# Around the second block's ends: the values' halves, the last two rows and the last additions in another order

**Profile.** How to read it: one execution, slowest core, us unless ns; L and a number is a source line. 1 busy time by engine, 2 the same in 40 slices (tenths; PEclk the granted TensorE clock), 3 DMA queues, 4 the chain that set the end, 5 groups by cost and what they waited for, 6 DMA issues and landing times.

```text
span 3221.4 us, 36265 instructions
## 1 busy us (share of the span) xinstructions
PE 2989.7 (93%) x13572; PEld 2007.5 (62%) x13572; DVE 2074.9 (64%) x4762; ACT 641.3 (20%) x1596; POOL 620.7 (19%) x558
## 2 busy tenths in 40 slices
PE   8999999999999999999998888888989988888877
PEld 8958997895986898797685333333448543333322
DVE  7744532776764533476475877777757487777775
ACT  1113121111102223021252111111125321111110
POOL 0010000101001000100012444334421144444442
PEclk9999999999999999999999999999999999999999
DMA  6443323454453323456237999999983599999998
GB/s 232 173 161 131 105 92 131 170 184 157 174 182 143 130 79 111 143 198 242 104 111 274 422 421 418 418 409 417 420 346 125 217 416 421 421 418 414 411 421 349
DMA packets 114943, 830.46 MB, mean 258 GB/s; under 512 B 12880, under 2 KB 13136, under 8 KB 14160
## 3 DMA queue, kind: packets, MB, share of 16 engines
q0 software_dynamic: 73728, 536.90, 40.3%
q1 hardware_dynamic: 39456, 281.29, 24.2%
q10 hardware_dynamic: 1584, 9.95, 0.8%
HBM read 827.05 MB, written 1.05 MB: 257 GB/s over the span
## 4 chain that ended last, share of the span: by engine, by line
PE 63%; DMA 23%; DVE 8%; issue 5%; ACT 1%; POOL 1%; POOLq 0%; DVEq 0%; SPq 0%; ACTq 0%
DMA arena<-table_uv,idx 23%; PE bank L473 11%; PE bank L535 8%; PE bank L2458 8%; PE bank L379 6%; PE bank L711 5%; PE bank L460 4%; PE bank L947 3%; PE bank L2145 3%; PE bank L2330 2%; PE bank L406 2%; DVE arena L3084 1%; DVE arena L2821 1%; PE bank L609 1%; DVE diag L3092 1%
## 5 line engine op out<-in xcount | busy, mean ns | idle before, releaser
L2458 PE MATMUL bank<-arena,diag 128*128 128x512 f32 x2048 | 1014.6, 621 | 191.9 <-DVE diag L3092 184.9
L2458 PEld LDWEIGHTS bank<-arena,diag 128*128 128x128 f32 x2048 | 359.5, 191 | 722.8 <-DVE diag L3092 460.7
L3084 DVE CUSTOM_DVE_ANT_0 arena<-arena 128x1024 f32<-128x1024 f32 x512 | 625.5, 1222 | 256.2 <-DMA arena<-table_uv,idx 253.2
L3169 POOL DMA_INDIRECT arena<-table_uv,idx x512 | 543.5, 1061 | 927.5 <-PE bank L2458 710.9
L2698 ACT ACTIVATE dots<-dots 128x1 f32<-128x1 f32 x512 | 103.9, 203 | 1089.4 <-DVE dots L3084 1089.0
L1824 POOL TENSOR_TENSOR x_tok<-arena,ktail 128x1024 f32<-128x1024 f32 (+1 forms) x12 | 27.8, 2313 | 1513.7 <-ACT arena L976 1513.7
L460 PE MATMUL bank<-x,ring 128*128 128x128 f32 x1408 | 173.8, 278 | 12.9 <-DMA ring<-stream 12.9
L3092 DVE TENSOR_SCALAR diag<-cst,dots,soft 128x128 f32<-128x128 f32 x512 | 175.9, 344 | 0.0
L460 PEld LDWEIGHTS bank<-x,ring 128*128 128x128 f32 x1408 | 166.7, 194 | 14.1 <-issue 9.4
L711 PE MATMUL bank<-x,ring 128*128 128x256 f32 x768 | 173.1, 379 | 0.0
L379 PE MATMUL bank<-x,ring 128*128 128x256 f32 x768 | 170.5, 384 | 0.0
(11 more groups left out here) (651 smaller groups left out, 4321.6 us busy)
## 6 DMA issues: line engine op xcount, KB each, us to landing
ring<-stream SPq DMA_DIRECT2D x258, 1024.0 KB, 4.8
arena<-table_uv,idx POOLq DMA_INDIRECT x512, 13.0
ktail<-ln_rows ACTq DMA_DIRECT2D x6, 1024.0 KB, 4.8
arena<-mem_rows SPq DMA_DIRECT2D x2, 1024.0 KB, 10.6
arena<-stream SPq DMA_DIRECT2D x2, 1024.0 KB, 7.3
sq<-keys ACTq DMA_DIRECT2D x2, 1024.0 KB, 4.7
cst<-consts SPq DMA_DIRECT2D x1, 1547.0 KB, 8.0
cst<-consts SPq DMA_DIRECT2D x1, 1089.0 KB, 14.8
```

The costliest lines, as they stand in the source:

```text
L2458: last = mm(bank[4 + 2 * tt + half][:, :], diag[:, n % DIAGS, :], row_slot(n)[:, D + 512 * half:D + 512 * half + 512], start=(h == 0 and k ...
L3084: v.tensor_tensor_reduce(u, u, tok[:, tt, :], 1.0, 0.0, ALU.mult, ALU.add, dots[:, tt, k:k + 1]).then_inc(u_used.sem, 1)
L3169: g.indirect_dma_start(out=row_slot(n), out_offset=None, in_=peer_uv, in_offset=bass.IndirectOffsetOnAxis(ap=idx[:, h % 2, tt, k:k + 1], a ...
```

**Old kernel.**

| | before |
|---|---|
| time, median of 3 runs | 3222.66 us (3221.55 to 3223.17) |
| the profiled execution: time | 3223.21 us |
| the profiled execution: span | 3221.4 us |
| granted TensorE clock, mean | 0.99 |
| busy PE / VectorE / ScalarE / GpSimd | 93% / 64% / 20% / 19% |
| chain that ended last, by engine | PE 63%, DMA 23%, DVE 8%, issue 5% |

**Computes.**

```python
def second_block(x, mem, ...):
    for l in range(DEPTH):                      # 2 layers
        xn = rmsnorm(x, norm_mix[l])
        proj = xn @ w_in[l]                     # 1024 -> 10 groups of 256
        ...                                     # pool, conv, diff attention, short conv
        y_mem = memory_attention(u_mem, mem, mem_norm[l], w_mem_kv[l], mem_qk_norm[l])
        ...
        x = x + cat @ w_out[l]
        x = x + peer_ffn(rmsnorm(x, norm_ffn[l]), peer_wq[l], peer_subkeys[l], peer_u[l], peer_v[l])
    return x

def memory_attention(u, mem, mem_g, w_kv, qk_g):
    kv = rmsnorm(mem, mem_g) @ w_kv             # keys and values of the 256 memory rows
    k, v = jnp.split(kv, 2, axis=-1)
    ...

def peer_ffn(xn, wq, subkeys, u_tab, v_tab):
    ...                                         # 8 heads choose 16 rows each for every token
    def chunk(args):
        ic, gc, xc = args
        act = jax.nn.gelu(jnp.einsum('ckd,cd->ck', u_tab[ic], xc), approximate=False)
        return jnp.einsum('ck,ckd->cd', (gc * act).astype(v_tab.dtype), v_tab[ic])
    ...
```

**Modification.** It has three parts. In the first layer's start, the turning of tile 0 moves between the two halves of the memory's values, and queries and keys are made tile by tile as in the second layer, with the turning of tile 1 in the middle of the keys of tile 0; ScalarE copies the values before it takes tile 1 by channel. In both layers row 510 is weighed right after its product and row 509's weighing, ahead of the product of row 511. In both layers the addition of tile 1's first half waits for the last matmul of that half alone, by a semaphore of its own.

```diff
@@ signals
         x_done = sig("x_done", 4)
+        last_half = sig("last_half", 1)
@@ tensor, start of a layer
                 if l == 0:
                     pe.wait_ge(memg_ready.sem, memg_ready.at(l, 1))
                     project(S_MEMK)
-                    to_channels(l, 0, 0)
-                    project_values(l, S_MEMV, memg, lambda: to_channels(l, 0, 1))
-                    for tt in range(TT):
-                        xn_waits(l, 0, tt)
-                    project(S_DQ)
-                    project(S_DK)
-                else:
-                    xn_waits(l, 0, 0)
...
+                    project_values(l, S_MEMV, memg, lambda: to_channels(l, 0, 0))
+                xn_waits(l, 0, 0)
+                project_tile(S_DQ, 0, range(2 * KC))
+                project_tile(S_DK, 0, range(KC))
+                to_channels(l, 0, 1)
+                project_tile(S_DK, 0, range(KC, 2 * KC))
+                xn_waits(l, 0, 1)
+                project_tile(S_DQ, 1, range(2 * KC)).then_inc(slab_done.sem, 1)
+                project_tile(S_DK, 1, range(2 * KC)).then_inc(slab_done.sem, 1)
@@ tensor, rows
+                        if n == GATHERS - 1 and half == 0:
+                            last.then_inc(last_half.sem, 1)
                     last.then_inc(v_used.sem, 1)
@@ scalar
                     by_channel(l, 0, 0)
+                    values(S_MEMV, mvz)
                 by_channel(l, 0, 1)
-                if l == 0:
-                    values(S_MEMV, mvz)
@@ vector, sums_of_rows
-                        dve.wait_ge(v_used.sem, v_used.at(l, GATHERS - TOPK * (1 - tt)))
+                        if tt == 1 and half == 0:
+                            dve.wait_ge(last_half.sem, last_half.at(l, 1))
+                        else:
+                            dve.wait_ge(v_used.sem, v_used.at(l, GATHERS - TOPK * (1 - tt)))
                         add_rows(tt, half, 4 + 2 * tt + half).then_inc(x_done.sem, 1)
@@ vector, rows
                     product(n)
-                    if n > 0:
+                    if 0 < n < GATHERS - 1:
                         weigh(n - 1)
...
-                weigh(GATHERS - 1)
+                    if n >= GATHERS - 2:
+                        weigh(n)
```

**After the run.** The kernel needs nearly the same time, 0.14% less.

| | before | after |
|---|---|---|
| time, median of 22 runs each | 3222.81 us | 3217.99 us |
| ratio of the times, with its 95% interval | | 0.9986 [0.998, 0.9991] |
| the profiled execution: time | 3223.21 us | 3217.64 us |
| the profiled execution: span | 3221.4 us | 3215.8 us |
| granted TensorE clock, mean | 0.99 | 0.99 |

The time fell by 4.8 us (3222.81 - 3217.99), 0.15%; the prediction was 3216.9 us with a range of 3214.8 to 3219.3. The interval of the ratio stands for a gain of 2.9 to 6.4 us. One of the 22 runs after took 3483.69 us at a granted clock of 0.85, a slow state that the ratio leaves out. One correction to the text ahead: the page's x512 gathers are those of both layers. Each layer has 256, so what is called row 510 there is the last row but one of a layer.

The account below looks back on a forecast made before the run. TensorE was taken to set the end between the two blocks, where the change acts most. Gains of 4.4 + 0.7 + 0.64 = 5.7 us took 3222.66 to 3216.9 us, range 3214.8 to 3219.3 us.

Parts of the forecast that it names:

- The order, 4.4 us at its own place: Between the two blocks: the first value half fills TensorE's idle time and tile order follows, ending at about 1591.8, 4.4 us earlier.
- The slow half of the values follows the wait, so it goes when the wait goes: Between the blocks: the first value half, 4.84 us behind 3.07 us of idle, would take 3.45 us with the idle filled.
- The end, 0.7 us for the products and 0.64 for an addition: At the kernel's very end: earlier weighing of row 510 saves about 0.7 us, adding the first half under later products 0.64.
- Nothing at the first layer's end: At the first layer's end TensorE is already busy with a turning, so no gain was counted there.
- I take it that the whole rest moves by that much: After the first layer's start: TensorE goes on to the next projections, so everything later comes 4.4 us earlier.
- The strongest way to slower: Between the blocks: a new 3 us wait, queries and keys slow, 15.16 becomes 20.3 us; about 3225 us; chance of slower 0.05.
- The sum: Whole kernel: 4.4 us between the blocks plus 0.7 and 0.64 at the very end make 5.7 us, just short of 0.2%.

**Why the prediction was near, and where it was off.**

**The main cause.** The time fell from 3222.81 to 3217.99 us because TensorE no longer waits 3.07 us for the first scaled rows between the two blocks. It computes half of the memory's values there, stays at the full clock, and begins the gate projection 22.95 us behind the end of the memory keys instead of 27.45, which is 4.50 us: the 3.07 us of waiting and 1.90 us that the lower clock had cost behind it, less 0.47 us that the tile order takes longer. With this new start alone the kernel took 3219.69 us against 3222.71. A kernel that only computed this half once more in the idle time, and so saved no work, kept the granted clock at 1.00 and had the 1.90 us back (1.53 net, as the useless half is longer than the wait). A kernel with only the values' place changed won 3.17 us there, and the tile order brings the other 1.34 by hiding the copies of the second turning. The end brings 1.4 us more, and in the traces 0.97 us is lost again in the first layer's gathers.

**The order, 4.4 us at its own place.** Right, by mechanism and size: it was 4.50 us, and every piece of the sum took the time that the trace before had given it (3.45, 0.87 and 3.46 us, then 15.17 for the tile order against 15.16 forecast).

**The slow half of the values follows the wait, so it goes when the wait goes.** Right, though the prediction gave no cause. The granted clock was 1.00 in the wait and 0.64, 0.50 and 0.75 in the three stretches behind it; in the changed kernel it was 1.00 throughout. The Trainium skill, TensorE: Matmul & The Clock Gate, Part 1, says that a gate grants the engine half or all of its 2.4 GHz by how busy it has lately been; the trace agrees, with 0.50 and 1.00 as the two levels. The same section of the Trainium skill also says that the number of slow matmuls differs from run to run of one kernel; in two traces of the kernel before the slow turning and half took 1.59 and 4.64, and 1.61 and 4.61 us, nearly the same, and 1.97 and 4.00 in a kernel that differs from it only at the end. In a kernel that repeats a wait of 3.16 us, 33 waits of 39 were followed by a loss.

**The end, 0.7 us for the products and 0.64 for an addition.** Right: 9.10 us became 7.65 from the last row's product on VectorE to the end of the span, 0.75 up to the first addition that starts behind TensorE's last product (5.29 to 4.54) and 0.70 from there on, where one addition is gone (3.81 to 3.11). With this part alone the time was 3221.55 us against 3222.71; the interval of that ratio, 0.9985 to 1.0004, also holds no gain.

**Nothing at the first layer's end.** Right: 5.19 us from the last row's product to the next queries in both kernels; a turning and then 3.60 us of products fill TensorE's time there in both.

**"I take it that the whole rest moves by that much."** This step, that a gain between the blocks reaches the end whole, is the one that failed in the traces. Up to the first layer's first gather it holds: 131.72 us in both kernels. Across the gathers it does not: in the two traces the first layer's took 668.39 and 669.36 us, so 0.97 us of the 4.88 gained until then was given back. The difference arises in the first rows. In eight traces, of these two kernels and of kernels with one part changed, the product of the sixteenth row starts 50.10 to 51.12 us behind the first gather where the gathers last under 669 us, and 51.49 and 51.87 us in the two where they last longer; the rest takes 617.2 to 617.9 us in all eight. These are two stretches from about 18 us behind the first gather on, in the table by stretches (the last three numbers are the granted clock, the DMA share and GB/s), of the kernel before:

```profile
1746.00:1750.00 4.00, 2.07 (x7) 1.11 (x8) 3.91 (x16) 0.20 (x1) 0.00 (x0) 1.00 1.02 426
1750.00:1754.00 4.00, 3.97 (x15) 2.13 (x14) 3.90 (x16) 0.41 (x2) 1.76 (x2) 1.00 0.82 274
```

and of the kernel after:

```profile
1741.10:1745.10 4.00, 2.93 (x6) 1.39 (x7) 3.97 (x18) 0.41 (x2) 0.00 (x0) 0.75 1.00 416
1745.10:1749.10 4.00, 4.00 (x14) 2.36 (x14) 3.93 (x11) 0.20 (x1) 1.96 (x2) 0.82 0.54 168
```

After, the clock fell once more while the first rows were weighed, and the first row's products took 2.90 us, against 1.98 before:

```profile
1747.93 1.98 PE L2458 MATMUL bank<-arena,diag 128*128 128x512 f32 x4 [2.28 <-DVE diag L3092]
...
1742.17 2.90 PE L2453 MATMUL bank<-arena,diag 128*128 128x512 f32 x4 [2.28 <-DVE diag L3088]
```

A gather into one of the eight row slots waits until TensorE has used the row in it (the first of these gathers started 3.72 us behind the start of the first row's products after, 2.80 before), and the transfers slackened to 168 GB/s, against 274 in the same place before. Five other traces, one of the kernel before once more and four of kernels without the whole new start, have no such second fall there, and 667.74 to 668.84 us; with the new start alone it was there again, with 669.10 us. From 22 to 30 us behind the first gather the two traces with the fall moved 270 and 273 GB/s, the six without it 310 to 359. That the fall makes the difference is read from these traces; no run took it away alone. Whether the new start brings it about, or only chance, stays open. The times alone do not settle it: with the new start alone the kernel took 3219.69 us, 3.0 us less where 4.5 were gained at its place, and with the half computed twice 3223.02 us, no less at all where 1.53 were gained, but both intervals still hold the whole gain.

**The strongest way to slower, a new wait with queries and keys at the slow pace behind it.** It did not come: TensorE has no wait between the memory keys and the gate projection, and its granted clock stays at 1.00 there.

**The sum.** 4.4 + 0.7 + 0.64 = 5.7 us against 4.8 measured. The terms measured 4.50, 0.75 and 0.70 in the traces; against them stand the gathers' part and the scatter of lengths that no part of the change touches (the memory keys alone ended up to 1.5 us apart between the traces, the second layer's gathers took 662.86 to 665.18 us). The gain's interval, 2.9 to 6.4 us, holds 5.7 too, so the 0.9 us that lack are not clear of the scatter, and how near the time came is in part luck.

**What to carry to other kernels.**

Look at the granted clock behind every wait of TensorE: moving independent work into a wait of 3.07 us brought these and 1.90 us more behind it. Follow a gain to the next stage that another resource sets, and expect a part of it to change there: of 4.88 us gained in front of 670 us of gathers, 3.91 were left behind them in the traces. When two kernels differ by 0.1%, compare them stretch by stretch, since stretches with fixed work repeated within 0.04 us here (131.70 to 131.74) while the time of the kernel before scattered from 3220.26 to 3226.43.

**What was not expected.**

In a kernel that repeats 48 dense products and a wait of 3.16 us 40 times, the same wait had two outcomes in one execution: the first block behind a wait was slow, and after six blocks without a loss, every one of the 32 blocks that followed lost 1.45 to 1.68 us. The slow blocks make the loop's period longer (15.2 to 15.5 us between starts against 13.8), and from the first of these 32 on no block was without a loss again.
